# The down projection's first weight chunk starts before the last inner tile is done

### What is the reference?

```python
def swiglu(x, w_gu, w_down):
    g, u = jnp.split(x @ w_gu, 2, axis=-1)
    return (jax.nn.silu(g) * u) @ w_down
...
        if i % 2 == 0:
            ff = swiglu(x, ffn_w_gu[i // 2], ffn_w_down[i // 2])
        ...
        x = layer_norm(DEEPNORM_ALPHA * x + ff, ln_g[i, 1], ln_b[i, 1])
        x = x + (p[i] @ ple_w_proj[i]) * jax.nn.sigmoid(x @ ple_w_gate[i])
```

### What does the change do?

The wait for all inner tiles moves from ahead of the down stage to ahead of its second chunk. What is left ahead of the first chunk is the wait that the step already had for its bank, `DRAINED["down"] - 2`: all inner tiles but the last. The first round of four chunks is written out ahead of the loop, which now has three rounds.

```diff
-            def down_step(q, i, j, last):
+            def down_step(q, i, j):
                 weights(q, j)
+                if j == 1 and isinstance(i, int):
+
+                    pe.wait_ge(drained, DRAINED["down"])
                 if j % 2 == 0:
                     free_of(DRAINED["down"] + 4 * i + j - 2)
                 for k in range(KF // 2):
...
                 mm.then_inc(chunk_done, 1)
 
-            pe.wait_ge(drained, DRAINED["down"])
-            quads(pe, "down", down_step)
+            first_down = BASE["down"] // RAW
+            for j in range(RAW):
+                down_step(first_down, 0, j)
+            with pe.Fori(1, COUNT["down"] // RAW) as i:
+                for j in range(RAW):
+                    down_step(first_down + i, i, j)
             mean(1)
```

### What did one profiled run look like?

One profiled execution on the slowest core, in us unless ns is written; L12 is line 12 of the kernel. 1 busy time (PEld: TensorE's weight loads), 2 busy tenths in 40 slices (PEclk: granted clock), 3 DMA queues, 4 the chain that ended last, 5 costly groups with the idle time before them and its releaser, 6 DMA issues.

```text
span 1312.4 us, 16779 instructions
## 1 busy us (share of the span) xinstructions
PE 1242.6 (95%) x6093; PEld 1032.3 (79%) x6094; DVE 654.5 (50%) x857; ACT 538.4 (41%) x723; POOL 53.5 (4%) x67
## 2 busy tenths in 40 slices
PE   7999999999999999999999999999978899999768
PEld 6889998578888887887678789987667788877557
DVE  5334544633333332322753345535575676677874
ACT  3225442442233322111632223322665565676742
POOL 0000000000000000000000000000001211131000
PEclk9999999999999999999999999999988999999979
DMA  6331122323333333330334653122397697789851
GB/s 194 97 97 49 49 65 60 101 80 96 96 96 97 97 115 107 92 88 21 111 93 87 67 100 50 49 82 71 108 332 250 207 331 238 250 294 323 286 225 56
DMA packets 199015, 174.12 MB, mean 133 GB/s; under 512 B 7601, under 2 KB 163313, under 8 KB 198961
## 3 DMA queue, kind: packets, MB, share of 16 engines
q1 hardware_dynamic: 195264, 160.01, 41.6%
q0 software_dynamic: 3120, 11.27, 2.3%
q10 hardware_dynamic: 576, 2.10, 0.4%
HBM read 164.19 MB, written 9.18 MB: 132 GB/s over the span
## 4 chain that ended last, share of the span: by engine, by line
PE 85%; DVE 5%; issue 3%; ACT 3%; DMA 3%; ACTq 0%; SPq 0%; DVEq 0%; POOLq 0%
PE bank L775 25%; PE bank L776 25%; PE bank L777 25%; DMA raw<-moe_w_down 2%; PE bank L1163 2%; PE bank L1164 2%; DVE w_lo L1797 2%; PE bank L869 1%; PE bank L1205 1%; PE bank L1139 1%; DVE x_exact L1915 1%; ACT w_hi L1650 1%; PE bank L1092 1%; PE bank L958 0%; PE bank L962 0%
## 5 line engine op out<-in xcount | busy, mean ns | idle before, releaser
L1797 DVE TENSOR_TENSOR w_lo<-raw,w_hi 128x1024 fp32r<-128x1024 f32 (+4 forms) x212 | 289.7, 1377 | 182.9 <-ACT w_hi L1321 131.4
L775 PE MATMUL bank<-x_hi,w_hi 128*128 128x512 f32 x672 | 264.6, 394 | 11.5 <-DVE w_lo L1797 4.5
L777 PE MATMUL bank<-x_hi,w_lo 128*128 128x512 f32 x672 | 262.7, 391 | 0.0
L776 PE MATMUL bank<-x_lo,w_hi 128*128 128x512 f32 x672 | 262.6, 391 | 0.0
L1321 ACT CAST w_hi<-raw 128x1024 fp32r<-128x1024 f32 (+3 forms) x133 | 143.1, 1076 | 214.5 <-PE bank L777 214.5
L775 PEld LDWEIGHTS bank<-x_hi,w_hi 128*128 128x128 f32 x672 | 126.8, 189 | 44.1 <-DVE w_lo L1797 7.3
L775 PE MATMUL bank<-w_hi,x_hi 128*128 128x256 f32 (+2 forms) x448 | 148.9, 332 | 12.5 <-issue 6.7
L777 PEld LDWEIGHTS bank<-x_hi,w_lo 128*128 128x128 f32 x672 | 126.7, 189 | 26.5
L776 PEld LDWEIGHTS bank<-x_lo,w_hi 128*128 128x128 f32 x672 | 126.7, 189 | 25.6
L776 PE MATMUL bank<-w_lo,x_hi 128*128 128x256 f32 (+2 forms) x448 | 146.1, 326 | 0.0
L777 PE MATMUL bank<-w_hi,x_lo 128*128 128x256 f32 (+2 forms) x448 | 146.1, 326 | 0.0
(11 more groups left out here) (344 smaller groups left out, 1873.7 us busy)
## 6 DMA issues: line engine op xcount, KB each, us to landing
raw<-ffn_w_gu SPq DMA_DIRECT2D x44, 512.0 KB, 3.8
raw<-moe_w_gu SPq DMA_DIRECT2D x24, 768.0 KB, 7.2
raw<-a_w_qkv SPq DMA_DIRECT2D x24, 512.0 KB, 3.8
raw<-moe_w_gu SPq DMA_DIRECT2D x32, 384.0 KB, 6.0
raw<-moe_w_down SPq DMA_DIRECT2D x16, 768.0 KB, 7.4
raw<-ffn_w_down SPq DMA_DIRECT2D x16, 704.0 KB, 4.5
raw<-kvf_w SPq DMA_DIRECT2D x16, 512.0 KB, 6.7
ring<-moe_w_down SPq DMA_DIRECT2D x16, 512.0 KB
```

The costliest lines, as they stand in the source:

```text
L775: pe.matmul(o, s_hi, m_hi, start=start, stop=False, skip_group_check=True)
L776: pe.matmul(o, s_hi, m_lo, start=False, stop=False, skip_group_check=True)
L777: return pe.matmul(o, s_lo, m_hi, start=False, stop=stop, skip_group_check=True)
L1797: return dve.tensor_tensor(dst, a, b, ALU.subtract)
```

### What were the times without the change?

| what | value |
|---|---|
| time, median of three | 1316.91 us |
| profiled execution | 1314.12 us, span 1312.4 us |
| PE busy | 1242.6 us, 95% of the span |
| DVE, ACT busy | 654.5 us (50%), 538.4 us (41%) |
| PE in the stretches 440 to 495, 504 to 540, 540 to 590 us | busy 55.00 of 55, 36.00 of 36, 50.00 of 50 us; granted clock 1.00 |
| PE in the stretch 495 to 504 us | busy 5.81 of 9 us |
| low part of the last inner tile but one | 488.09 us, takes 0.69 us |
| DMA in 480 to 630 us | 82 GB/s on the mean |

### Faster or slower?

Change in run time: -0.43%.

| | before | changed |
|---|---|---|
| time, median | 1317.49 us (1315.0 to 1320.03, 8 runs) | 1311.64 us (1309.66 to 1313.54, 8 runs) |
| profiled execution, its span | 1314.12 us, 1312.4 us | 1311.23 us, 1309.5 us |
| PE, 495 to 504 us | busy 5.81 of 9 us | busy 9.00 of 9 us |

The ratio is 0.9957, interval 0.9943 to 0.9971: 5.7 us less, between 3.8 and 7.5. In a second measurement (experiment 2) it was 0.9959 (0.9942 to 0.9975).

What follows compares the result with a forecast made beforehand. The prediction took TensorE to bound the kernel where the change acts, busy at full clock on both sides of one 3.19 us standstill. The sum was 1316.9 - 3.3 = 1313.6 us, range 1311.2 to 1316.6 us.

Steps and rivals of the forecast that it cites:

- within 0.3%: Whole kernel: time stays within 0.3% of before, as 3.3 us is 0.25%; chance 0.63, against faster 0.32 and slower 0.05.
- The first down chunk can run in the gap: Between last gate-and-up and first down matmul: TensorE's 3.19 us standstill gets filled, start moves from 499.99 to about 496.65 us.
- No new wait takes the old one's place: Second down chunk, near 504.1 us: last inner tile (499.65 us) and its low weights (501.78 us) are both early.
- Code costs may spoil it: Written-out round, then loop entry: standstills up to 3.5 us each; both together cost 6.7 us, giving 1320.3 us; slower 0.05.
- TensorE is at full clock on both sides, so 3.3 us is the whole sum: Stretches around the gap: TensorE busy every microsecond at full clock, so the 3.3 us earlier start is all on the path.

Runs made afterwards that it cites:

- experiment 2: The changed kernel measured again beside the kernel before on one chip, with the split wait and the kernel before rerun: ratio 0.9959 (0.9942 to 0.9975), 1310.93 us.

### Why the time fell by more than was predicted

The prediction was 1313.6 us, range 1311.2 to 1316.6 us, and within 0.3% as the likeliest class, at 0.63. The measured 1311.64 us lies in the range, near its lower end; 0.43% is outside the class that was held likeliest. Point by point:

- *The first down chunk can run in the gap, so the start moves 3.3 us forward.* Right. In the traces the first down matmul came 3.58 us after the last gate-and-up matmul and now comes 0.23 us after it: 3.35 us.
- *No new wait takes the old one's place.* Right. The last inner tile (500.12 us) and the second chunk's weights (502.25 us) are there when the second chunk begins at 504.58 us, and TensorE is busy in all 9.00 us from 495 to 504.
- *Code costs may spoil it: the loop's end was hidden under the gap.* They did not where the change acts: the matmuls follow one another there, also in a kernel with the wait split and all four rounds kept in the loop. In the whole execution TensorE's two waits for nothing that the profile shows came to 6.2 us, before to 6.7 us.
- *TensorE is at full clock on both sides, so 3.3 us is the whole sum.* This is the step that failed: the sum has no term for the clock, which was read from one execution in which the standstill of 3.19 us left the clock alone. Over the runs the mean granted clock, as a share of full speed, is 0.9810 before and 0.9834 with the change, and this is worth about 2.6 us. That the measured time still lies in the range is luck in part, as the range was not drawn for this.

The main cause is the standstill ahead of the down stage. Its 3.35 us are gone, and with them comes a higher clock. A fit over the 203 runs with a clock on record, with one level for each kernel and one slope for the clock, gives 1.1 us for each 0.001 of the mean granted clock. At equal clock (0.982) the changed kernel is 3.2 us faster, 1312.7 against 1315.95 us, which is about the standstill's 3.35 us; its clock brings 0.0024 x 1.1 us / 0.001 = 2.6 us.

That the standstill has to do with the clock is shown by filling it. With 15 matmuls run in it whose result is dropped, so that the down stage starts no earlier, the kernel took 1314.51 us against 1317.24 us, ratio 0.9979 (0.9967 to 0.999), and the clock was 0.9832 against 0.9807. At equal clock this kernel is no faster than the one before (1315.86 against 1315.95 us): its whole gain is clock. Thirty-one instructions that only count a semaphore, put at TensorE's start with the standstill left as it was, moved the later instructions without filling it, and gained nothing: 1.0004 after the 4.23 us later start is taken off, clock 0.9808 against 0.9812.

Where in the execution the clock is gained is only in part shown. In four of five traces with the standstill the matmuls right behind it stand 0.43 us apart, not 0.23, and the third chunk's weights come 1.4 us later after the first down matmul (10.60 against 9.22 us); in none of six without it. But four of these six have such a stretch in the gate stage instead, near 640 us, which costs 1.3 us, and none of the five has it. By these counts the stretch behind the standstill is worth 4/5 x 1.4 = 1.1 us and the one in the gate stage gives back 4/6 x 1.3 = 0.9 us. So the traces account for 3.35 + 1.1 - 0.9 = 3.6 us of the 5.5 to 5.9 us by which the medians fell. The other 2 us or so come with the higher mean clock, and which stretches bring them stays open.

The written-out first round may carry a part. By itself, with the standstill left in, it took 1314.38 and 1314.98 us against 1317.24 and 1316.37 us (0.9984 and 0.9988, the second with an interval that touches 1.0002). At equal clock that is 0.7 us faster than before, 0.3 us of it a shorter standstill; the rest is a clock of 0.9822, and why it is higher no run shows. The wait split alone, with all four rounds in the loop, gained 0.9982 and 0.9972, less than the whole change: at equal clock it is 2.6 us faster than before, but its clock, 0.9809, is that of before. One of its two traces has TensorE standing 8.78 us at the entry of the expert loop for nothing that the profile shows, at a granted clock of 0.85 from 940 to 990 us where the other has 0.90. With its instructions moved by the same 31 counting instructions it reached 0.9959 net of the later start, the changed kernel's ratio, though the intervals overlap.

The Trainium skill (TensorE: Matmul & The Clock Gate, Part 1) says that the number of matmuls that a kernel runs at the low clock as it warms up differs from run to run of one kernel. Behind the standstill the traces show the like: two of the unchanged kernel differ, 1.00 and 0.81 in the granted clock of 495 to 504 us.

### What carries over to other kernels?

A standstill of TensorE between two full stretches is priced by its length and by what the clock may lose with it, here about 2.6 us on 3.35 us over many runs; one trace in which the clock held does not rule that out, so look for the same standstill in a second trace. To learn which part is clock, fill the standstill with work and leave the start where it is, or compare the kernels at equal mean clock. A half-clock stretch that is gone in one place may stand in another, so the mean clock of many runs says more than one stretch. Before two single executions are compared, compare their half-clock stretches: here one in another stage, at 637 us, hid 1.3 us of the gain.

### What did the runs show that was not expected?

- Thirty-one instructions on TensorE that only count a semaphore put its first matmul at 8.87 us instead of 4.64 us.
- TensorE with more work was faster: 15 more matmuls in the standstill, 2.7 us less in the median.
- The runs of one kernel spread by 6.8 to 9.5 us (1313.18 to 1319.96 us for the kernel before in one set of 29 runs), and most of it follows the mean granted clock (0.984 and 0.979 at these two ends).
- One execution stood 8.78 us at the entry of the expert loop, where the ten others waited 3.2 to 3.9 us for x_lo.
